# Rotary embedding and key doubling in front of the recurrent group norm, and four gate octets moved, in a two-layer hybrid decoder on one Trainium2 core

## The chip, the cores and the metric

The kernel runs on one core of one Trainium2 chip. The metric is the device time of one execution in microseconds; the time before is the median of three executions, 1780.99 us (1777.65 to 1786.28).

## The reference

A trunk of two decoder layers over 256 tokens of width 1024, in float32. Each layer is

```
h = RMSNorm(x);  [p_A | p_B | p_C | p_D] = h @ W_in
o_A = sparse attention(p_A)      compressed + selected blocks + window, each gated
o_B = causal pooling(p_B)
o_C = RWKV-7 time mixing(p_C)    delta-rule state per head, then a group norm
o_D = gated linear attention(p_D)
x += W_out( sum_i sigmoid(h Wg_i + bg_i) * (o_i Wb_i) )
x += CrossAttn(RMSNorm(x), RMSNorm(mem))
x += SwiGLU(RMSNorm(x)) on layer 0, top-2-of-8 expert SwiGLU on layer 1
```

The parts that the change touches are these. In the sparse attention, queries and keys are turned by a partial rotary embedding: of the 64 elements of a head, `t1` (0 to 7) and `t2` (8 to 15) become `t1*c - t2*s` and `t2*c + t1*s`. Keys and values for compression are cut into 15 blocks of 32 tokens at a stride of 16, go through a small network, and give compressed keys and values to which the queries attend; then come the attention over selected blocks and the one over the window. In the time mixing, the output of the scan passes a group norm per head: `y = (y - mean) * rsqrt(var + eps) * ln_g`, a bonus is added, and the result is multiplied by `g`. The gates of the merge, `sigmoid(h Wg_i + bg_i)`, need only `h` and the weights, so their products can be made at any point of a layer.

## The kernel before

The kernel is written engine by engine: one program for SyncE (SP), TensorE, ScalarE and VectorE, each a list of steps (`PLAN`: norm, project, rwkv, nsa, pool, gla, merge, norm, cross, norm, then ffn or moe) that runs in the written order and is tied to the others by semaphores. Nothing is scheduled by a planner: the order of the calls is the order on the engine. All weights lie in one stream in HBM, cut into slabs of three octets (an octet is 8 blocks of 128x128); SP loads slabs into a ring of four, and refills a place when TensorE's first product on the next slab raises `slab_read` (`first`, L612). TensorE thus has to use the octets in stream order.

Of the merge's gates, 24 blocks of 128 columns (six of eight column blocks for each of four branches) are made ahead of time, between the steps of the branches, to fill TensorE's waits. `gate(l, g)` (L692) makes number `g`: it waits until ScalarE has copied the gate before (`early_copied`), and runs 8 products of 128x128 by 256 tokens into bank 7. `copy_gate(l, g)` (L1476 ff.) empties the bank with the bias added. One such octet of the stream is called a gate octet here.

The places around the change, TensorE first:

- `rwkv` (L914): after four chunks of the scan, TensorE multiplies `rw_y` by the ones matrix for the mean (bank 0), runs `gate(l, 0)`, multiplies the squares `rw_y2` by ones for the variance (bank 1, L1038), and runs gates 1 to 3 (L1039).
- `nsa` (L739): it waits for `roped`, turns (transposes through the identity, L621) the queries into bank 0, the two kinds of keys into bank 1 and the doubled compression inputs `kc_dup` into banks 2 and 3, raises `nsa_turned`, waits for `kc_copied`, makes 32 compression products on `blocks` (each two matmul records, 128x32 weights), and then gates 4 to 7 with one small step of the compression behind each. Then the compressed probabilities are turned (`cmp_pturned`), TensorE waits for ScalarE's copy of them (`cmp_pcopied`, L1529), makes the compressed output, and goes through four units of attention (L810 ff.): scores of the next unit, gate 8+2n, the unit's probabilities turned, gate 9+2n, the unit's values. Gate 15 and the turned output close the step.
- VectorE: `rwkv` (L1968) copies and scales through the chunks, waits for ScalarE's copy of the mean, subtracts, squares, waits for the variance, takes root and reciprocal (a round through ScalarE), and makes `oT` (`rw_out`). `nsa` (L1838) doubles the compression inputs into `kc_dup` (L1844), applies the rotary embedding (L1852, six tensor_tensor operations of helper L1738), clears the pad of `blocks` (L1854, L1855), and after `nsa_turned` copies the turned inputs into `blocks` with eight copies (L1862).
- ScalarE: `rwkv` (L1567) and `nsa` (L1509) copy the same gates out of bank 7 in the same order (records of L1481), among the exponentials (L1498) and the copies of turned probabilities (L1507).

`arena` is one SBUF region in which the steps' tiles overlie each other (`Carve`). The recurrent step's long-lived tiles fill its first 6144 columns; the tiles of its group norm (`rw_y`, `rw_yc`, `rw_y2`, `rw_r`) follow at `work` = 6144.

In the trace one product in float32 is two matmul records, so an octet is 16 records.

## Time and profile before

| | us |
|---|---|
| median of three executions | 1780.99 |
| lowest, highest | 1777.65, 1786.28 |
| the profiled execution, its own time | 1777.27 |
| its span, first to last instruction | 1775.5 |
| TensorE busy | 1663.5 (94%) |
| VectorE busy | 588.2 (33%) |
| ScalarE busy | 446.5 (25%) |
| mean granted TensorE clock | 0.974 |

The busy shares are means over the whole span. The recurrent step's end and the sparse attention lie at about 154 to 248 us in layer 0 and 765 to 858 us in layer 1, the experts at 1065 to 1766 us. In rows of the timeline, "x16" counts the records that were merged into the row, and the bracket at the end gives the idle time of the engine before the row and the instruction that ended it. L600 is the helper through which all products go, L621 that of the turns.

### The profile page before, as it was taken

The page shows a single profiled execution, that of the slowest core. Times are in us where ns is not written, and L with a number is a line of the kernel's source. Part 1 is how long each engine was busy: PE and PEld are TensorE (multiplying, and loading weights), DVE is VectorE, ACT ScalarE, POOL GpSimd, SP SyncE. Part 2 cuts the span into 40 slices and gives each one's busy share as a digit, 9 for nine tenths or more (in the row PEclk, how much of TensorE's full clock was granted, in tenths as well). Part 3 has the DMA queues.
Part 4 walks back from the last instruction along what each step waited for, and adds up shares of the span by engine and source line. Part 5 has one row for each costly group of instructions (what it writes and reads, how often), then busy time and mean ns, then how long its engine had stood idle before and what let it go on. Part 6 is the DMA issues. An engine that isn't in the chain of part 4 may idle for free.

```text
span 1775.5 us, 31153 instructions
## 1 busy us (share of the span) xinstructions
PE 1663.5 (94%) x14012; PEld 1193.5 (67%) x14012; DVE 588.2 (33%) x999; ACT 446.5 (25%) x766; POOL 0.2 (0%) x4
## 2 busy tenths in 40 slices
PE   7998989998999899989899979999999999999997
PEld 6577778886999875777778755555555555555553
DVE  2543226624555425233365222211221222122211
ACT  2401333335333322013234321111111111112112
POOL 0000000000000000000000000000000000000000
PEclk9999999998999999999999969999999999999999
DMA  8212223342554422232234439998999899989991
GB/s 334 107 38 107 108 107 125 143 146 103 192 200 178 178 107 72 73 110 104 94 120 170 170 139 393 416 411 329 414 417 413 334 412 416 413 336 410 416 405 62
DMA packets 60949, 409.27 MB, mean 231 GB/s; under 512 B 4368, under 2 KB 4752, under 8 KB 27920
## 3 DMA queue, kind: packets, MB, share of 16 engines
q1 hardware_dynamic: 60528, 405.94, 58.4%
q8 instruction: 114, 1.87, 0.4%
q10 hardware_dynamic: 288, 1.31, 0.2%
q14 instruction: 19, 0.16, 0.0%
HBM read 406.19 MB, written 1.05 MB: 229 GB/s over the span
## 4 chain that ended last, share of the span: by engine, by line
PE 84%; DVE 6%; DMA 5%; ACT 4%; issue 1%; SPq 0%; DVEq 0%; ACTq 0%
PE ps L600 81%; PE ps L621 3%; DMA pairs_last<-stream 2%; DMA ring<-stream 2%; DVE arena L1738 2%; DVE arena L1735 1%; DVE arena L2121 0%; ACT arena L1481 0%; DVE x L1738 0%; ACT arena L1419 0%; DVE arena L1862 0%; ACT arena L1507 0%; DVE arena L1780 0%; DMA par<-params 0%; DVE gate_up_w L1738 0%
## 5 line engine op out<-in xcount | busy, mean ns | idle before, releaser
L600 PE MATMUL ps<-ring,arena 128*32 128x128 f32 (+3 forms) x3504 | 332.3, 376 | 15.8 <-DVE arena L1862 7.0
L1738 DVE TENSOR_TENSOR arena<-arena,ps 128x512 f32<-128x512 f32 (+3 forms) x190 | 110.9, 583 | 675.8 <-ACT arena L1696 528.3
L600 PE MATMUL ps<-hT,ring 128*128 128x256 f32 x1216 | 282.1, 389 | 4.3 <-ACT arena L1481 3.8
L600 PEld LDWEIGHTS ps<-ring,arena 128*32 128x32 f32 (+1 forms) x3504 | 175.2, 127 | 139.2 <-issue 79.2
L600 PEld LDWEIGHTS ps<-hT,ring 128*128 128x128 f32 x1216 | 232.0, 194 | 46.1 <-ACT arena L1481 10.5
L600 PE MATMUL ps<-h_parts,gate_up_w 128*128 128x256 f32 x1440 | 179.2, 284 | 6.2 <-DVE gate_up_w L1738 5.0
L600 PEld LDWEIGHTS ps<-h_parts,gate_up_w 128*128 128x128 f32 x1440 | 176.2, 191 | 10.6 <-issue 6.3
L600 PE MATMUL ps<-arena 64*64 64x64 f32 (+10 forms) x2160 | 160.8, 261 | 19.6 <-issue 4.8
L600 PE MATMUL ps<-pairs_first,arena 128*64 128x256 f32 (+3 forms) x1744 | 157.4, 369 | 1.7 <-DMA pairs_first<-stream 1.7
L600 PEld LDWEIGHTS ps<-arena 64*64 64x64 f32 (+4 forms) x2160 | 127.2, 151 | 47.0 <-issue 18.9
L600 PE MATMUL ps<-pairs_last,arena 128*64 128x256 f32 (+3 forms) x1600 | 153.4, 376 | 4.5 <-DMA pairs_last<-stream 3.7
L1696 ACT ACTIVATE arena<-ps 128x512 f32<-128x512 f32 x88 | 52.5, 597 | 395.3 <-PE ps L600 395.3
L600 PEld LDWEIGHTS ps<-pairs_first,arena 128*32 128x32 f32 (+1 forms) x1744 | 82.5, 123 | 58.9 <-issue 31.8
L600 PEld LDWEIGHTS ps<-pairs_last,arena 128*64 128x64 f32 (+1 forms) x1600 | 79.4, 125 | 60.3 <-issue 30.4
L621 PEld LDWEIGHTS ps<-con,arena 128*128 128x128 f32 (+3 forms) x354 | 49.0, 156 | 103.1 <-issue 49.5
L1738 DVE TENSOR_TENSOR gate_up_w<-ring,gate_up_w 128x1024 fp32r<-128x1024 f32 (+1 forms) x54 | 88.8, 1658 | 29.1 <-ACT gate_up_w L1408 16.0
L1699 ACT COPY arena<-ps 128x512 f32<-128x512 f32 x88 | 51.5, 586 | 181.0 <-PE ps L600 115.2
L621 PE MATMUL ps<-con,arena 128*128 128x128 f32 (+3 forms) x354 | 71.9, 318 | 23.3 <-DVE arena L1780 20.4
L600 PE MATMUL ps<-ring,hT 128*128 128x384 f32 x256 | 88.2, 499 | 4.7 <-ACT big L1469 4.4
L600 PEld LDWEIGHTS ps<-ring,hT 128*128 128x128 f32 x256 | 48.3, 193 | 41.1 <-ACT big L1469 8.1
L1481 ACT ACTIVATE arena<-ps,par 128x256 f32<-128x256 f32 x48 | 22.5, 472 | 165.9 <-PE ps L600 165.9
L600 PE MATMUL ps<-down_w,hid 128*128 128x512 f32 x264 | 63.4, 389 | 0.0
(248 smaller groups left out, 1213.7 us busy)
## 6 DMA issues: line engine op xcount, KB each, us to landing
ring<-stream SPq DMA_DIRECT2D x78, 1536.0 KB, 6.4
ring<-stream SPq DMA_DIRECT2D x44, 2048.0 KB, 15.7
pairs_last<-stream SPq DMA_DIRECT2D x22, 2048.0 KB, 14.9
pairs_first<-stream SPq DMA_DIRECT2D x22, 2048.0 KB, 15.6
ring<-stream SPq DMA_DIRECT2D x44, 1024.0 KB, 11.3
pairs_last<-stream SPq DMA_DIRECT2D x22, 1024.0 KB, 10.5
pairs_first<-stream SPq DMA_DIRECT2D x22, 1024.0 KB, 10.5
con<-consts SPq DMA_DIRECT2D x1, 2175.0 KB, 22.4
```

Source lines behind the costliest of these rows:

```text
L600: return pe.matmul(o, a, b, start=start, stop=stop, skip_group_check=True)
L621: return pe.transpose(o, i, conc("ident")[0:n, 0:n])
L1481: act.activation(early[:, j, i, :], bank(7)[:, half * 256:half * 256 + 256], ACT.Identity, bias=parc(l, "b_gate", 8 * i + j)).then_inc(ear ...
L1696: act.activation(pair_silu.rearrange("p (b h) f -> p b h f", b=2), gates, ACT.Silu)\
L1699: act.copy(pair_hidT.rearrange("p a b -> p (a b)"), bank(2)).then_inc(pair_copied, 1)
L1735: link(dve.reciprocal(a, a))
L1738: return dve.tensor_tensor(o, a, b, op)
```

## The change

VectorE's doubling of the compression inputs, its rotary embedding and the two small writes into `blocks` move from the head of `nsa` into `rwkv`, between the last chunk and the group norm, with a wait for the last chunk product (`seq_pe`) in front. The tiles `kc_dup`, the four rotary temporaries and `blocks` are moved into the first 6144 columns of the arena, over tiles that the chunks have done with, clear of the group norm's tiles. The variance goes to bank 5 instead of bank 1, which the key turns write.

On TensorE and ScalarE four gate octets move: 2 and 3 from the end of `rwkv` to behind the turns, in front of the wait for `kc_copied`; 8 from behind unit 1's scores to behind the turned compressed probabilities; 14 from in front of the last unit's turned probabilities to behind them. The order of the octets among themselves stays 0 to 15.

```diff
--- before.py
+++ after.py
@@ -245,11 +245,14 @@
         c = Carve()
         qT = c(2, SEQ)
         kT = c(2, SEQ)
+        kc_dup = c(TT, 4, 2, HD)
+        rope_a, rope_b, rope_c, rope_d = (c(2, 8, 8) for _ in range(4))
+        blocks = c(2, 16, 32)
+        assert c.at <= 6144, c.at
         prob = c(2, 4, SEQ)
         probT = c(8, P)
         att_tmp = c(4, HD)
         o_tm = c(TT, 4, HD)
-        blocks = c(2, 16, 32)
         folded = c(2, P)
         hid_c = c(2, 2 * N_CMP)
         hid_pe = c(2)
@@ -258,9 +261,7 @@
         kcT = c(N_CMP)
         cprob = c(2, 4, N_CMP)
         cprobT = c(8, P)
-        rope_a, rope_b, rope_c, rope_d = (c(2, 8, 8) for _ in range(4))
         gates = c(TT, 12)
-        kc_dup = c(TT, 4, 2, HD)
         c = Carve(D)
         ca_oT = c(2, SEQ)
 
@@ -751,6 +752,8 @@
                             m = turn(bank(2 + j)[:, (2 * g + tt) * P:(2 * g + tt + 1) * P],
                                      kc_dup[:, tt, 2 * j + g, :, :].rearrange("p a b -> p (a b)"))
                 m.then_inc(nsa_turned, 1)
+                for g in range(2, N_TAIL):
+                    gate(l, g)
                 pe.wait_ge(fill_copied, 10 * (l + 1))
                 pe.wait_ge(kc_copied, l + 1)
                 for j in range(2):
@@ -802,6 +805,7 @@
                 for h in range(8):
                     m = turn(bank(4, 2)[0:N_CMP, h * P:(h + 1) * P], cprob[:, h // 4, h % 4, :])
                 m.then_inc(cmp_pturned, 1)
+                gate(l, 8)
                 pe.wait_ge(cmp_pcopied, l + 1)
                 for h in range(8):
                     m = mm(bank(6)[:, h * HD:(h + 1) * HD], cprobT[0:N_CMP, h, :],
@@ -813,10 +817,10 @@
                         if n >= 1:
                             pe.wait_ge(score_max, u)
                         scores(u2, t2, keys(a2, t2))
-                    gate(l, 8 + 2 * n)
+                    if n in (1, 2):
+                        gate(l, 8 + 2 * n)
                     turn_probs(u, P * (tt + 1))
-                    if n < 3:
-                        gate(l, 9 + 2 * n)
+                    gate(l, 9 + 2 * n if n < 3 else 14)
                     if n == 0:
                         pe.wait_ge(cmp_added, l + 1)
                     else:
@@ -1035,9 +1039,8 @@
                 mm(bank(0), conc("ones"), rw_y.rearrange("p a b -> p (a b)")).then_inc(rw_pe, 1)
                 gate(l, 0)
                 pe.wait_ge(rw_dve, 7 * l + 7)
-                mm(bank(1), conc("ones"), rw_y2.rearrange("p a b -> p (a b)")).then_inc(rw_pe, 1)
-                for g in range(1, N_TAIL):
-                    gate(l, g)
+                mm(bank(5), conc("ones"), rw_y2.rearrange("p a b -> p (a b)")).then_inc(rw_pe, 1)
+                gate(l, 1)
 
             def merge(l):
                 pe.wait_ge(o_copied, 2 * l + 1)
@@ -1509,6 +1512,8 @@
             def nsa(l):
                 act.wait_ge(nsa_turned, l + 1)
                 act.copy(kT[:, :, :].rearrange("p a b -> p (a b)"), bank(1)).then_inc(kT_copied, 1)
+                for g in range(2, N_TAIL):
+                    copy_gate(l, g)
                 act.wait_ge(cmp_quarters, l + 1)
                 act.copy(folded.rearrange("p a b -> p (a b)"), bank(4)[:, 0:2 * P]).then_inc(cmp_folded, 1)
                 copy_gate(l, 4)
@@ -1529,8 +1534,11 @@
                 act.copy(cprobT[0:N_CMP, :, :].rearrange("p a b -> p (a b)"),
                          bank(4, 2)[0:N_CMP, :]).then_inc(cmp_pcopied, 1)
                 for n in range(4):
-                    copy_gate(l, 8 + 2 * n)
+                    if n < 3:
+                        copy_gate(l, 8 + 2 * n)
                     copy_probs(6 * l + n, P * (n % 2 + 1))
+                    if n == 3:
+                        copy_gate(l, 14)
                     if n < 3:
                         probs(6 * l + n + 1, P * ((n + 1) % 2 + 1))
                     copy_gate(l, 9 + 2 * n)
@@ -1609,8 +1617,7 @@
                 warm(ACT.Sqrt)
                 copy_gate(l, 0)
                 root(rw_r)
-                for g in range(1, N_TAIL):
-                    copy_gate(l, g)
+                copy_gate(l, 1)
 
             def merge(l):
                 if l == 0:
@@ -1837,22 +1844,6 @@
 
             def nsa(l):
                 dve.wait_ge(rw_out, l + 1)
-                dve.wait_ge(fill_copied, 10 * (l + 1))
-                if l == 0:
-                    dve.wait_ge(trig_done, 1)
-                for tt in range(TT):
-                    dve.tensor_copy(kc_dup[:, tt, :, :, :], spread(
-                        ptm[:, tt, TM_KC:TM_KC + 256].rearrange("p (a b) -> p a b", a=4), 2, 2))
-                heads = ptm[:, :, 0:512].rearrange("p t (h d) -> p t h d", d=HD)
-
-                def table(s):
-                    return spread(trig[:, s, 0:2, :], 2, 8)
-
-
-                rope(heads[:, :, :, 0:8], heads[:, :, :, 8:16], table(0), table(1),
-                     rope_a, rope_b, rope_c, rope_d).then_inc(roped, 1)
-                dve.memset(blocks[:, :, :, 31:32], 0.0)
-                dve.tensor_copy(blocks[:, :, :, 30:31], parc(l, "pe", 0, 32).rearrange("p (j k a) -> p j k a", j=2, a=1))
                 dve.wait_ge(nsa_turned, l + 1)
                 for j in range(2):
                     src = bank(2 + j).rearrange("p (g m a b) -> p a b g m", g=2, a=8, b=2)
@@ -2091,11 +2082,29 @@
                     dec = rw_ep[:, :, ch * C_RW + C_RW - 1:ch * C_RW + C_RW].broadcast_to([P, 2, HD])
                     tt_(new, new, dec, ALU.mult).then_inc(seq_dve, 1)
 
+                dve.wait_ge(seq_pe, 16 * (l + 1))
+                dve.wait_ge(fill_copied, 10 * (l + 1))
+                if l == 0:
+                    dve.wait_ge(trig_done, 1)
+                for tt in range(TT):
+                    dve.tensor_copy(kc_dup[:, tt, :, :, :], spread(
+                        ptm[:, tt, TM_KC:TM_KC + 256].rearrange("p (a b) -> p a b", a=4), 2, 2))
+                heads = ptm[:, :, 0:512].rearrange("p t (h d) -> p t h d", d=HD)
+
+                def table(s):
+                    return spread(trig[:, s, 0:2, :], 2, 8)
+
+
+                rope(heads[:, :, :, 0:8], heads[:, :, :, 8:16], table(0), table(1),
+                     rope_a, rope_b, rope_c, rope_d).then_inc(roped, 1)
+                dve.memset(blocks[:, :, :, 31:32], 0.0)
+                dve.tensor_copy(blocks[:, :, :, 30:31], parc(l, "pe", 0, 32).rearrange("p (j k a) -> p j k a", j=2, a=1))
+
                 dve.wait_ge(rw_act, 8 * l + 8)
                 link(tt_(rw_yc, rw_y, rw_r, ALU.subtract))
                 tt_(rw_y2, rw_yc, rw_yc, ALU.mult).then_inc(rw_dve, 1)
                 dve.wait_ge(rw_pe, 7 * l + 7)
-                rooted(rw_r, dve.tensor_scalar(rw_r.rearrange("p a b -> p (a b)"), bank(1), GN_EPS, None, ALU.add))
+                rooted(rw_r, dve.tensor_scalar(rw_r.rearrange("p a b -> p (a b)"), bank(5), GN_EPS, None, ALU.add))
                 link(tt_(rw_yc, rw_yc, rw_r, ALU.mult))
                 link(dve.scalar_tensor_tensor(out=rw_bonus, in0=rw_bonus, scalar=64.0, in1=v,
                                               op0=ALU.mult, op1=ALU.mult))
```

## Rows read from the trace of the kernel before

**Rows 1.** The page: busy us, share, instructions of each engine

```profile
PE 1663.5 (94%) x14012; PEld 1193.5 (67%) x14012; DVE 588.2 (33%) x999; ACT 446.5 (25%) x766; POOL 0.2 (0%) x4
```

**Rows 2.** Waits, the whole span: who waited for whom, us, times, longest

```profile
PE ps L600 <- DMA ring<-stream: 6.6, 4, 1.9
```

**Rows 3.** Timeline of layer 0, group norm to compression: start, us, engine, line, op

```profile
155.05 1.12 PE L600 MATMUL ps<-arena,con 128*128 128x512 f32 x2 [0.69 <-ACT arena L1606]
156.83 1.42 DVE L1738 TENSOR_TENSOR arena<-arena 128x512 f32<-128x512 f32 x2 [2.80 <-ACT arena L1608]
...
160.32 3.65 PE L600 MATMUL ps<-hT,ring 128*128 128x256 f32 x16
...
167.67 0.69 DVE L1738 TENSOR_TENSOR oT<-arena 128x512 f32<-128x512 f32 x1
168.39 0.77 DVE L1844 COPY arena<-big 128x512 f32<-128x512 f32 x2
...
168.82 3.72 PE L600 MATMUL ps<-hT,ring 128*128 128x256 f32 x16 [0.56 <-ACT arena L1481]
...
170.47 0.09 DVE L1854 MEMSET arena<- 128x32 f32 x1
...
173.25 1.04 PE L621 MATMUL ps<-con,arena 128*128 128x128 f32 x8
...
174.33 3.34 DVE L1862 COPY arena<-ps 64x240 f32<-64x240 f32 x8 [3.72 <-PE ps L621]
...
177.82 3.34 PE L600 MATMUL ps<-ring,arena 128*32 128x128 f32 x64 [3.52 <-DVE arena L1862]
```

**Rows 4.** Timeline of layer 0, compressed attention and unit 1

```profile
201.01 0.99 ACT L1529 COPY arena<-ps 15x1024 f32<-15x1024 f32 x1
202.05 3.43 PE L600 MATMUL ps<-arena 15*128 15x64 f32 x24 [2.11 <-ACT arena L1529]
...
205.41 4.99 PE L600 MATMUL ps<-hT,ring 128*128 128x256 f32 x16
205.59 1.22 DVE L1816 SCALAR_TENSOR_TENSOR arena<-ps,con 128x1024 f32<-128x1024 f32 x1 [0.75 <-PE ps L600]
...
208.10 0.17 DVE L1820 TENSOR_SCALAR stat<-stat 128x4 f32<-128x4 f32 x1
...
210.96 3.72 PE L600 MATMUL ps<-hT,ring 128*128 128x256 f32 x16
```

**Rows 5.** Timeline of layer 0, the last two units

```profile
231.55 0.51 ACT L1498 ACTIVATE arena<-arena,stat 128x256 f32<-128x256 f32 x1
...
233.43 0.19 ACT L1498 ACTIVATION_READ_ACCUMULATOR arena<-arena,stat 128x1 f32 x1
...
235.55 3.67 PE L600 MATMUL ps<-hT,ring 128*128 128x256 f32 x16
...
241.29 1.97 PE L600 MATMUL ps<-big,arena 128*128 128x64 f32 x16 [1.19 <-ACT arena L1507]
```

**Rows 6.** Timeline of layer 1, the same places

```profile
788.44 3.52 PE L600 MATMUL ps<-ring,arena 128*32 128x128 f32 x64 [3.52 <-DVE arena L1862]
...
816.03 5.17 PE L600 MATMUL ps<-hT,ring 128*128 128x256 f32 x16
```

**Rows 7.** Windows: stretch, us, busy per engine, granted clock, DMA share, GB/s

```profile
155.05:177.82 22.77, 18.12 (x85) 14.43 (x86) 13.93 (x28) 5.18 (x9) 0.00 (x0) 0.99 0.38 138
177.82:181.10 3.28, 3.28 (x65) 3.08 (x65) 0.57 (x1) 0.00 (x0) 0.00 (x0) 0.56 0.02 5
205.40:210.40 5.00, 5.00 (x20) 4.20 (x19) 2.61 (x3) 0.00 (x0) 0.00 (x0) 0.74 0.45 164
377.77:384.00 6.23, 6.04 (x35) 5.20 (x35) 0.92 (x3) 4.64 (x11) 0.00 (x0) 1.00 0.00 0
1065.00:1766.00 701.00, 686.60 (x7174) 379.37 (x7176) 130.11 (x219) 113.06 (x185) 0.00 (x0) 1.00 0.94 378
```

**Rows 8.** Timeline of the experts' stage, weight loads of 32 columns

```profile
1753.32 1.69 PEld L600 LDWEIGHTS ps<-ring,arena 128*32 128x32 f32 x64 [0.39 <-issue]
```

## The prediction

> **What bounds the kernel now.** I read the page first: TensorE is busy for 94% of a span of 1775.5 us [rows 1]. That is an average over different stages, so I split it. From 1065 us on (the experts of layer 1) the DMA engines are 0.94 busy; before that, the table of waits names no DMA for TensorE between the start of layer 0's recurrent branch and 1000 us: all four waits for the ring lie behind 1000 us [rows 2]. The expert stream starts only when layer 1's merge is done, and everything behind that point is ordered relative to it. So the recurrent branch and the attention of both layers lie on the path that sets the end, each microsecond one for one, and in them TensorE is the engine to follow: the chain is a string of octets (one gate octet is 16 matmul records, 3.72 us) broken by idle gaps. Next I read the timeline of those gaps, with the engine that ended each. Three are of interest, and each occurs once in each layer:
>
> - 3.52 us before the compression products (177.82 us), ended by VectorE's block copies of L1862 [rows 3].
> - 2.11 us before the compressed attention's output products (202.05 us), ended by ScalarE's copy of the turned probabilities [rows 4].
> - 1.19 us before the last unit's value products (241.29 us), ended again by ScalarE's copy of probabilities [rows 5].
>
> Layer 1 repeats all three at the same lengths, 610.6 us later (788.44 against 177.82); one of them stands [rows 6]. Two of the three have a second cost. The granted clock falls from 1.00 to 0.50 (from 2.4 to 1.2 GHz) behind the first two gaps: 177.82 to 181.10 us was run at 0.56, and in 205.40 to 210.40 us it averaged 0.74 [rows 7]. Gate octet 8, which lies there, took 4.99 us in layer 0 and 5.17 in layer 1 instead of 3.72 [rows 4, 6].
>
> **Part 1: rotary embedding and key doubling ahead of the group norm (VectorE).** The moved instructions run from 168.39 to 170.56 us; with the last small copy beside the memset, 2.24 us [rows 3]. They now start when the last chunk product is done, which was at 154.36 us: TensorE had been idle for 0.69 us when the ones product began at 155.05 [rows 3]. VectorE has nothing to do there, it sat idle for 2.80 us until ScalarE's copy of the means at 156.83 [rows 3]. So the block ends at about 154.41 + 2.24 = 156.65, some 0.2 us before the group norm needs the engine: cost 0. The new wait on the chunk products holds nothing that could have run earlier, as the group norm behind it needs those products too. If the cover is gone (the block takes longer in its new place), there is a second cover: VectorE's difference and square end at 158.25, and TensorE reaches the second ones product only when gate octet 0 is done, about 159.5, so the first 1.2 us of lateness cost nothing either. The bound from the other side is nothing below 0, since the group norm's start hangs on ScalarE's copy and not on VectorE.
>
> **Part 2: octets 2 and 3 behind the turns.** Before: octet 1 from 160.32 to 163.97; then 0.56 us idle, octet 2, 0.56 us idle, octet 3 (168.82 to 172.54), 16 turns until 174.29, 3.52 us idle [rows 3]. The 0.56 us are the wait for ScalarE to empty bank 7, since every octet writes there. After: octet 1 until 163.97, the turns directly (they need no bank 7, and the rotary embedding is done at about 156.5), 174.29 - 172.54 = 1.75 us, until 165.72. Bank 7 has been copied meanwhile, so octet 2 starts at once, until 169.44; 0.56 us; octet 3 until 173.72. VectorE's group norm isn't moved: it ends at 168.36 [rows 3], and the eight block copies of 3.34 us follow at once, since the turns are done: 171.74. TensorE arrives 2.0 us later than that, so the 3.52 us vanish and the compression products start at 173.7 instead of 177.82. **Gain 3.52 + 0.56 = 4.1 us.** ScalarE's order changes with it (kT copy, then the two bank copies), and what is queued behind its wait for the turns is only those copies and the fold, none due before. The octets stay in the order in which the stream holds them, so SP's queue keeps its order; the slab that octet 3 releases comes back 173.72 - 3.72 - 168.82, about 1.2 us later than before, against a ring four slabs deep on which no wait in this stretch hangs [rows 2].
>
> **Part 3: octet 8 behind the turned compressed probabilities.** Before: turns until 199.94, idle until 202.05 for the copy that began at 201.01 and took 0.99 us; octet 8 follows the output products and unit 1's scores [rows 4]. After: octet 8 fills the gap and 1.6 us more; the copy is long done. Its own bank wait is met (octet 7 was copied while the turns ran). **Gain 2.11 us**, plus 0.12 us that octet 9 waited for octet 8's bank copy (an estimate: the turns before it end at about 210.84, it starts at 210.96). What loses cover is the turn of unit 0's probabilities, whose exponentials ended before ScalarE's 201.01 copy [rows 4], so at no cost, and unit 1's softmax. It goes from VectorE's shift and maximum (205.59 to 208.27, 2.7 us) [rows 4] to ScalarE's four exponentials (2.1 us, as 231.55 to 233.62 in unit 3) [rows 5], and ScalarE copies octet 9's bank only behind them: ready 2.7 + 2.1 + 0.5 = 5.3 us from the end of the scores. TensorE asks for the bank for octet 10 after the turns, octet 9 (3.72), the value products and unit 2's scores, some 5.6 us by the same timeline (an estimate). A few tenths of margin: I take 0, bound 0.5 us a layer.
>
> **Part 4: octet 14 behind the last turns.** Unit 3's exponentials end at 233.62, before octet 13 does, so the turns can follow unit 2's value products at 235.6 without octet 14 between [rows 5]. ScalarE's copy of 1.0 us then runs beside the octet. **Gain 1.19 us**, and octet 15 finds its bank copied. The bank of the second ones product (1 to 5) is only there to keep bank 1 free for the turns and costs nothing: the same product and the same read.
>
> Idle time gained per layer: 4.08 + 2.23 + 1.19 = 7.50 us; two layers **15.0 us**. Bounds of this sum: 10 (part 3's tight spot and some lateness in part 2) to 15.5.
>
> **The clock.** If the low stretches go with the gaps that precede them, the work in them runs at the higher level. Compression products: 64 matmul records of 32 columns in 3.34 us at 0.56 [rows 3, 7]; in the experts' stage, at 1.00, 64 weight loads of that shape took 1.69 us [rows 7, 8]. So 1.6 us in layer 0, about the same in layer 1. Octet 8: 4.99 - 3.72 = 1.27 and 5.17 - 3.72 = 1.45 us; a further 0.2 us a layer for the end of unit 1's scores, an estimate from the 0.56 to 0.74 of these windows. Sum 1.6 + 1.6 + 1.27 + 1.45 + 0.4 = **6.3 us**. The low end is 0 (the low stretches stay, or others come), the high end is this, and I take the high end, as both low stretches begin right behind the two longest gaps; the 22.8 us before 177.82, with several gaps of 0.56 to 0.7 us and 16 turns in them, were granted 0.99 [rows 7].
>
> A rule of the Trainium skill speaks against that. First the rows: the stretch 377.77 to 384.00 us holds two lots of 8 turns of the norm and then the cross-attention's query products, and it was granted 1.00 [rows 7]. The Trainium skill (TensorE: Matmul & The Clock Gate, Part 4: PE-mode transpose) says that transposes don't keep the array's clock up as matmuls do. By that rule the 16 turns between octets 1 and 2 would act as a gap of their own, and the low clock would stay there; that is part of rival B.
>
> **The rivals.**
> A, the forecast: gaps and low stretches both go, 15.0 + 6.3 = 21.3 us. Chance 0.60.
> B, the gaps go, but low stretches of the same cost stand in the same or other places (behind the turns at 165.7, or in the output products, 24 short matmuls in a row). Gain 15.0 us, 1766. Chance 0.22.
> C, the wait is replaced: the VectorE block runs longer than 2.24 us because ScalarE copies and reads at the same time, the group norm ends late and TensorE waits for the block copies again, beyond the margins of 1.2 and 2.0 us; or ScalarE's queue of bank copies makes octets 3 and 10 wait. It takes 2 to 6 us a layer from the gain: total gain 9 to 17 with the clock; 1770. For it speaks only the 0.2 us of nominal margin; against it the 3.2 us of reserve behind that. Chance 0.13.
> D, slower: the work is packed more tightly and the clock falls more often in the stages after it, whose gaps are shifted. Now 205.40 to 210.40 us shows a price of about 1.3 us for one such stretch on an octet [rows 4, 7]; D outweighs the 15 us from some 12 new stretches on, a mean clock of about 0.965 instead of the 0.974 of the whole run. At 16 stretches it gives 1787. Against it: the long dense experts' stage holds 1.00 [rows 7]. Chance 0.05.
> That the change doesn't do what it says (roped late, so that the turns hold octets 2 and 3 up) would need 163.97 - 156.5 = 7.5 us of lateness, and is in C.
>
> **How the numbers follow.** The profiled execution took 1777.27 us, its span 1775.5. By A it becomes 1756.0. The median of the three runs shown is 1780.99, 3.7 above the profiled one, and my number is for the median: 1780.99 - 21.3 = 1759.7, rounded to 1759.5. A's own range is 1755 to 1764. The range that should hold 8 in 10 reaches over B and C's centre, 1752 to 1770, its low end being the profiled execution's level with a little more gain. A measurement of this kernel can tell about 0.5%, 8.9 us, from no change; faster means under 1772.1. A and B lie there, and half of C: 0.60 + 0.22 + 0.06 = 0.88. C's rest and a little of D are within 0.5%: 0.08. Slower: 0.04.
>
> **What would show it.** After the change the timeline should show the moved VectorE block in the former gap ahead of the group norm, the group norm starting at the same distance from the chunk products (2.8 us), turns directly behind octet 1, no idle time before the compression products, block copies that end some 2 us before them, octet 8 at 3.72 us beside ScalarE's copy, and the last value products directly behind octet 14. The granted clock should be 1.00 in the compression products, which then take about 1.7 us. From the start of the rotary block to the pooling products each layer should be 10.6 us shorter, and nothing behind should change its length. The forecast is wrong if the low clock turns up again there (B), if the block copies still end the wait (C), or if the merge, the feed-forward or the experts get longer.

## The result, and the profile after

| | before | after |
|---|---|---|
| median (4 runs each) | 1779.65 us | 1750.93 us (1747.14 to 1759.44) |
| ratio, 95% interval | | 0.9839 (0.9807 to 0.9872) |
| profiled execution, its span | 1777.27, 1775.5 | 1747.82, 1746.0 |
| mean granted TensorE clock | 0.974 | 0.981 |

The changed kernel is 1.6% faster, 28.7 us by the medians; forecast were 21.3 us less and a range of 1752 to 1770 us. The forecast of 1759.5 us was counted from 1780.99, the median of three executions; with the fourth the median before is 1779.65. A second comparison (below) gives 0.9843 (0.9817 to 0.9868). The sign and the order of size were right; the gain was larger than forecast, and the median lies 1 us below the range.

The page after, the line that answers to [rows 1]: TensorE is busy 13 us less in all, although it makes the same 14012 products.

```profile
PE 1650.6 (95%) x14012; PEld 1183.9 (68%) x14012; DVE 588.3 (34%) x999; ACT 446.5 (26%) x766; POOL 0.2 (0%) x4
```

The timeline after, layer 0, from the mean's ones product to the compression products, answers to [rows 3] (start, us, engine, line, op, idle before):

```profile
151.64 0.77 DVE L2090 COPY arena<-big 128x512 f32<-128x512 f32 x2 [0.38 <-PE ps L601]
...
152.28 1.13 PE L601 MATMUL ps<-arena,con 128*128 128x512 f32 x2 [0.69 <-ACT arena L1614]
...
154.06 1.42 DVE L1745 TENSOR_TENSOR arena<-arena 128x512 f32<-128x512 f32 x2 [0.20 <-ACT arena L1616]
...
157.55 3.65 PE L601 MATMUL ps<-hT,ring 128*128 128x256 f32 x16
...
161.04 1.04 PE L622 MATMUL ps<-con,big 128*128 128x128 f32 x8
...
162.79 3.62 PE L601 MATMUL ps<-hT,ring 128*128 128x256 f32 x16
...
165.62 3.34 DVE L1853 COPY arena<-ps 64x240 f32<-64x240 f32 x8
166.44 0.47 ACT L1484 ACTIVATE arena<-ps,par 128x256 f32<-128x256 f32 x1 [2.87 <-PE ps L601]
...
166.97 3.72 PE L601 MATMUL ps<-hT,ring 128*128 128x256 f32 x16 [0.56 <-ACT arena L1484]
...
170.62 1.95 PE L601 MATMUL ps<-ring,arena 128*32 128x128 f32 x64
```

The rotary block (from L2090) fills VectorE's gap to 0.20 us, and the group norm's subtraction starts 1.78 us behind the ones product, as before (156.83 against 155.05). The turns (L622) stand directly behind octet 1. The block copies (L1853) end at 168.96, 1.66 us before the compression products at 170.62, which have no idle time ahead and take 1.95 us instead of 3.34.

The same for the compressed attention and the last unit, against [rows 4] and [rows 5]:

```profile
191.19 3.62 PE L601 MATMUL ps<-hT,ring 128*128 128x256 f32 x16
...
192.43 0.99 ACT L1534 COPY arena<-ps 15x1024 f32<-15x1024 f32 x1
194.74 3.06 PE L601 MATMUL ps<-arena 15*128 15x64 f32 x24
...
198.22 3.62 PE L601 MATMUL ps<-hT,ring 128*128 128x256 f32 x16
...
222.71 1.04 PE L622 MATMUL ps<-con,arena 128*128 128x128 f32 x8
223.59 3.62 PE L601 MATMUL ps<-hT,ring 128*128 128x256 f32 x16
227.04 1.89 PE L601 MATMUL ps<-big,arena 128*128 128x64 f32 x16
```

ScalarE's copy (L1534) now runs beside octet 8, which takes 3.62 us; the value products (227.04) follow octet 14 at once. The windows of these stretches after, against [rows 7] (stretch, us, busy per engine, granted clock, DMA): both were run at 1.00.

```profile
170.62:172.50 1.88, 1.88 (x65) 1.69 (x64) 0.00 (x0) 0.47 (x1) 0.00 (x0) 1.00 1.01 431
191.19:198.20 7.01, 7.01 (x46) 5.87 (x45) 0.97 (x2) 2.70 (x10) 0.00 (x0) 1.00 0.61 224
```

Where the 29.5 us of the two spans went shows in a table of stages, cut at the start of the same product in each trace. All figures are in us. A low-clock stretch is a piece of the trace in which TensorE's granted clock is 0.50; the brackets give how much of the stage lay in such stretches.

| stage | before | after | difference |
|---|---|---|---|
| start to the mean's ones product, layer 0 | 155.05 (6.8) | 152.28 (0) | -2.8 |
| **to the pooling products, layer 0** | 92.83 (6.8) | 81.28 (0) | **-11.55** |
| pooling and linear attention, layer 0 | 47.47 (0) | 47.47 (0) | 0 |
| merge up to the output products, layer 0 | 54.66 (3.4) | 53.16 (0) | -1.5 |
| output products to layer 1's ones product | 415.67 (23.9) | 418.96 (30.7) | +3.3 |
| **to the pooling products, layer 1** | 93.01 (6.8) | 81.28 (0) | **-11.7** |
| pooling and linear attention, layer 1 | 47.47 (0) | 47.47 (0) | 0 |
| merge up to the output products, layer 1 | 54.32 (3.4) | 53.02 (0) | -1.3 |
| output products to the experts | 99.31 (34.1) | 98.45 (30.7) | -0.9 |
| experts and end | 715.71 (7.6) | 712.66 (4.4) | -3.05 |

So 23.3 us lie where the change is, and 6.2 us in stages whose code is untouched. What these 6.2 us are was the question for the runs.

### The profile page after: what moved, and what is told of

Same layout as the page of the kernel before. It is cut to its first block, busy times and chain, and to the rows that moved or that the text cites. A ratio compares the mean times of both kernels' runs of the same rounds, so it can differ in the third digit from the quotient of the medians.

```text
span 1746.0 us, 31155 instructions
## 1 busy us (share of the span) xinstructions
PE 1650.6 (95%) x14012; PEld 1183.9 (68%) x14012; DVE 588.3 (34%) x999; ACT 446.5 (26%) x766; POOL 0.2 (0%) x4
## 4 chain that ended last, share of the span: by engine, by line
PE 85%; DVE 6%; DMA 5%; ACT 3%; issue 1%; SPq 0%; DVEq 0%; ACTq 0%
PE ps L601 81%; PE ps L622 3%; DMA pairs_last<-stream 2%; DMA ring<-stream 2%; DVE arena L1745 2%; DVE arena L1742 1%; DVE arena L2130 0%; DVE x L1745 0%; ACT arena L1422 0%; DVE arena L1787 0%; ACT arena L1484 0%; DMA par<-params 0%; DVE gate_up_w L1745 0%; ACT arena L1510 0%; DVE arena L2072 0%
## 5 line engine op out<-in xcount | busy, mean ns | idle before, releaser
L601 PEld LDWEIGHTS ps<-h_parts,gate_up_w 128*128 128x128 f32 x1440 | 173.5, 188 | 10.6 <-issue 6.3
L622 PEld LDWEIGHTS ps<-con,arena 128*128 128x128 f32 (+3 forms) x354 | 48.2, 155 | 103.3 <-issue 50.1
L622 PE MATMUL ps<-con,arena 128*128 128x128 f32 (+3 forms) x354 | 71.4, 316 | 23.3 <-DVE arena L1787 20.4
L601 PE MATMUL ps<-oT,ring 128*128 128x256 f32 x256 | 57.2, 381 | 1.5 <-DVE oT L1956 1.5
```

The lines of the kernel that those rows point to most:

```text
L601: return pe.matmul(o, a, b, start=start, stop=stop, skip_group_check=True)
L622: return pe.transpose(o, i, conc("ident")[0:n, 0:n])
```

## The experiments

All were compared with the kernel before, on the same chip. "Alone" means that the order of the work is otherwise that of the kernel before; the tiles' places in the arena and bank 5 for the variance are those of the changed kernel in all these versions. "The stretch" means that from the mean's ones product to the pooling products, given for layer 0 and layer 1. The code cuts show the lines that matter, with `...` for what is left out.

**The changed kernel again.**

> The changed kernel once more, to part what the change gives from what varies. In the first profiled execution the two stretches from the mean's ones product to the pooling products were 11.55 and 11.7 us shorter (23.2 in all, 21.3 forecast), but the span was 29.5 us shorter: 6.3 us lie in stages that the change doesn't touch (low-clock stretches in the recurrent steps and the merge, waits for the experts' slabs). Theory 1 (chance): the two stretches are again 23 us shorter, the other 6 us lie elsewhere or are gone, and the median of more runs goes to about 1757 (-23). Theory 2 (the change shortens later stages too): the 28 us gain comes back, and the same untouched stages are shorter again.

Measured: 1748.82 us against 1778.19, ratio 0.9843 (0.9817 to 0.9868). The two stretches are 81.28 and 81.28 us, the merges 52.76 and 53.13 us without a low-clock stretch. The gain comes back whole, so theory 1 (the rest was chance, and the gain falls to 23 us) fails. Of the rest, the merges repeat in both layers (1.2 to 1.9 us each), and so does the short start (152.35 us); the stage behind layer 0's merge is back at 415.92 us.

**The rotary block alone.** All octets are where they were. Against the changed kernel:

```diff
                 mm(bank(5), conc("ones"), rw_y2...).then_inc(rw_pe, 1)
-                gate(l, 1)
+                for g in range(1, N_TAIL):
+                    gate(l, g)
```

The same holds on ScalarE, and octets 2, 3, 8 and 14 are back at their old places.

> Only the rotary block ahead of the group norm (and bank 5); all octets where they were. Theory of the forecast: the turns still begin behind octet 3 at 172.5 us and the block copies behind them, so the 3.52 us gap stays: change 0 (within 2 us). Rival (VectorE's lateness was the cause of the gap): the 2.2 us come off each layer, -4.4 us.

Measured: 1780.43 us, ratio 1.0018 (0.9997 to 1.0038): nothing; the stretches are 93.07 and 93.06 us. The block copies still start only when the turns behind octet 3 are done. VectorE had waited 3.72 us for them before [rows 3]; now it waits 6.04:

```profile
169.50 1.04 PE L622 MATMUL ps<-con,big 128*128 128x128 f32 x8
...
171.52 3.34 DVE L1848 COPY arena<-ps 64x240 f32<-64x240 f32 x8 [6.04 <-PE ps L622]
...
175.01 3.50 PE L601 MATMUL ps<-ring,arena 128*32 128x128 f32 x64 [3.59 <-DVE arena L1848]
```

**Octets 2 and 3 alone.** The rotary block goes back behind `rw_out`, and octets 8 and 14 to their old places. Against the changed kernel:

```diff
             def nsa(l):
                 dve.wait_ge(rw_out, l + 1)
+                dve.wait_ge(fill_copied, 10 * (l + 1))
+                ...
+                rope(...).then_inc(roped, 1)
                 dve.wait_ge(nsa_turned, l + 1)
```

> Octets 2 and 3 behind the turns, but the rotary block behind the group norm as before. Theory of the forecast: the turns wait from 163.97 to about 170.5 us for the rotary block, then come 1.75 us of turns and 8.0 us of octets, so the compression products start 2.5 us later than before in each layer; with the low clock moved from the compression products to the turns and octet 2 the change is +4 to +8 us. Rival (the octets' place alone is what counts): -8 us or more.

Measured: 1791.19 us, ratio 1.0053 (1.0029 to 1.0078), slower by some 9 us by the ratio, a little more than the 4 to 8 expected. The stretches are 97.27 and 97.15 us, +4.4 and +4.1. TensorE waits 6.57 us for the rotary block, and the turns behind that run at the low clock (1.97 and 1.92 us for eight of them instead of 1.04):

```profile
179.61 1.97 PE L622 MATMUL ps<-con,big 128*128 128x128 f32 x8 [6.57 <-DVE big L1742]
181.37 1.92 PE L622 MATMUL ps<-con,arena 128*128 128x128 f32 x8
```

Neither half gains anything by itself: one gains nothing, the other loses.

**Both together, without octets 8 and 14.**

> Rotary block and octets 2 and 3 moved, octets 8 and 14 where they were. From the trace of the changed kernel: 4.43 us earlier at the compression products and 1.38 less in them, 5.8 us a layer, -11.6 us. The forecast's own terms were 4.1 + 1.6, -11.4. Rival (the parts overlap, so that one half gives nearly all): -20 us or near 0.

Measured: 1768.86 us, ratio 0.9937 (0.9914 to 0.9960), -11 us; the stretches are 87.02 and 86.98 us, 5.8 and 6.0 less. This is as expected.

**Octet 8 alone.**

```diff
                 m.then_inc(cmp_pturned, 1)
+                gate(l, 8)
                 ...
-                    gate(l, 8 + 2 * n)
+                    if n in (1, 2, 3):
+                        gate(l, 8 + 2 * n)
```

> Only octet 8 behind the turned compressed probabilities; the rest of the kernel before (and bank 5). From the trace of the changed kernel the stretch from those turns to octet 9 is 4.16 us shorter a layer (12.06 against 7.90): -8.3 us. The forecast's terms were 2.11 + 0.12 + 1.3 to 1.45 + 0.2, that is -7.7. If the low clock in octet 8 was not the gap's doing but the doing of the 24 short output and score records, it stays, and the change is -4.5 us.

Measured: 1770.13 us, ratio 0.9964 (0.9944 to 0.9985), -6 us; the stretches are 90.28 and 90.46 us, only 2.55 less each, where 4.16 were expected. Octet 8 itself is at full clock (3.62 us), but a low stretch has turned up 40 us behind it, after the 1.19 us gap, and now lies on octet 15:

```profile
237.16 2.07 PE L601 MATMUL ps<-big,arena 128*128 128x64 f32 x16 [1.19 <-ACT arena L1510]
239.02 5.30 PE L601 MATMUL ps<-hT,ring 128*128 128x256 f32 x16
```

That gap had carried no low stretch before. This is rival B's mechanism, seen in a part of the change; in the whole change octet 14 has closed that gap too.

**Octet 14 alone.**

> Only octet 14 behind the last turned probabilities. The forecast said 1.19 us a layer, the trace of the changed kernel shows 1.48 us: -3.0 us (-2.4 by the forecast). Rival: octet 15 then waits for ScalarE's copy of bank 7, and nothing is gained, 0.

Measured: 1772.14 us, ratio 0.9974 (0.9951 to 0.9997), -4.6 us. The stretches are 91.55 and 91.51 us, 1.3 and 1.5 less, and both merges are 53.14 us without a low stretch, -1.2 to -1.5 each. So this small part brings the merges' gain with it.

**The gaps filled with products.** The kernel before, with work of no use added (nothing of the result changes):

```diff
+                for kc in range(7):
+                    mm(bank(5)[:, 0:256], conc("causal", 0, P), hT[:, kc, :])
                 pe.wait_ge(fill_copied, 10 * (l + 1))
                 pe.wait_ge(kc_copied, l + 1)
...
                 m.then_inc(cmp_pturned, 1)
+                for kc in range(4):
+                    mm(bank(6)[:, 0:256], conc("causal", 0, P), hT[:, kc, :])
                 pe.wait_ge(cmp_pcopied, l + 1)
```

> The kernel before with work added and nothing moved: 7 products of 128x128 by 256 columns, of no use, in the gap ahead of the compression products and 4 in the gap behind the turned compressed probabilities, into banks that nobody reads then. Theory (the gaps bring the low clock): TensorE no longer idles, the two low stretches a layer go, the compression products take 1.9 us instead of 3.3 to 3.5 and octet 8 takes 3.7 instead of 5.0 to 5.2, so the kernel gets faster by about 6 us though it does more. Rival (the low clock comes from the shape of the work there, or by chance): 0, or slower by what the added products overrun.

Measured: 1773.68 us, ratio 0.9960 (0.9939 to 0.9982), -7 us by the ratio, with more work and no order changed. The stretch is 89.81 us in both layers against 92.83 and 93.01. The added products (182.35, 206.61), and what follows at full clock:

```profile
182.35 3.19 PE L600 MATMUL ps<-hT,con 128*128 128x256 f32 x14
186.04 1.96 PE L600 MATMUL ps<-ring,arena 128*32 128x128 f32 x64 [0.50 <-DVE arena L1866]
...
206.61 1.89 PE L600 MATMUL ps<-hT,con 128*128 128x256 f32 x8
208.89 3.06 PE L600 MATMUL ps<-arena 15*128 15x64 f32 x24 [0.39 <-ACT arena L1533]
211.87 3.72 PE L600 MATMUL ps<-hT,ring 128*128 128x256 f32 x16
```

The compression products take 1.96 us instead of 3.34 and octet 8 3.72 instead of 4.99, although TensorE still waits in both places (0.50 and 0.39 us). The gaps' second cost, the clock, is thus measured by itself: 3.0 us in layer 0 and 3.2 in layer 1, where the forecast had 3.1 and 3.25.

**The gaps filled with transposes.** The same two places of the kernel before, with 26 and 14 transposes (`turn(...)`) in place of the products.

> As the kernel with added products, but the gaps are filled with transposes through the identity (26 and 14 of 128x128). If transposes keep the clock as products do: -6 us as there. If they count as a gap, as the Trainium skill has it (TensorE: Matmul & The Clock Gate, Part 4: PE-mode transpose), the two low stretches a layer stay where they were and the change is about 0.

Measured: 1771.94 us, ratio 0.9959 (0.9941 to 0.9976). The stretch is 89.81 us in both layers, the same as with products, although TensorE had done nothing but transposes from 169.58 to 174.33 us:

```profile
169.58 1.04 PE L621 MATMUL ps<-con,big 128*128 128x128 f32 x8
170.45 1.04 PE L621 MATMUL ps<-con,arena 128*128 128x128 f32 x8
171.33 3.00 PE L621 MATMUL ps<-con,hT 128*128 128x128 f32 x26
175.01 1.96 PE L600 MATMUL ps<-ring,arena 128*32 128x128 f32 x64 [0.69 <-DVE arena L1866]
```

and the window of the compression products is granted 1.00:

```profile
175.01:176.80 1.79, 1.79 (x64) 1.69 (x64) 0.58 (x1) 0.00 (x0) 0.00 (x0) 1.00 0.00 0
```

Here transposes keep the clock up as products do. The Trainium skill (TensorE: Matmul & The Clock Gate, Part 4: PE-mode transpose) says that the full clock doesn't engage for such work. These float32 transposes were followed by 1.00 and go against it; the measurement decides.

**The merges: the changed kernel with the pooling step later.** Five useless products stand in front of the pooling step:

```diff
             def pool(l):
+                for kc in range(5):
+                    mm(bank(6)[:, 0:256], conc("causal", 0, P), hT[:, kc, :])
                 pe.wait_ge(o_copied, 2 * l + 1)
```

> The changed kernel with 5 useless products of 256 columns ahead of the pooling step, about 2.3 us of work of which 0.7 us fill a wait: 1.6 us more a layer. The question is the merge: it took 54.3 to 54.7 us in the seven traced merges of the kernel before and its near relatives and held one low-clock stretch, and 52.8 to 53.2 us without one wherever octet 14 is moved. Theory 1 (only when the merge's own gap comes, against the chip's count, decides): moved by 1.6 us the merge may fall back to 54.5 us, and the whole loses 3.2 + 3 = 6 us. Theory 2 (the tighter attention keeps the merge's clock up): the merge stays at 53 us, loss 3.2 us.

Measured: 1758.01 us, ratio 0.9895 (0.9868 to 0.9922), about 9 us slower than the changed kernel by the ratios, where 6 or 3.2 were expected. The products delay the pooling by 1.42 us (stretches of 82.70 us in both layers). Both merges have their low stretch again; that of layer 0 takes 54.31 us (293.59 to 347.90). Below is the first half of its gate products, with the window from their start, for the kernel before, the changed one and this one:

```profile
319.99 13.14 PE L600 MATMUL ps<-h_parts,gate_up_w 128*128 128x256 f32 x96 [2.41 <-DVE gate_up_w L1738]
319.99:324.00 4.01, 4.01 (x21) 4.01 (x22) 3.26 (x3) 0.00 (x0) 0.00 (x0) 0.58 0.00 0
```

```profile
305.67 11.63 PE L601 MATMUL ps<-h_parts,gate_up_w 128*128 128x256 f32 x96 [2.41 <-DVE gate_up_w L1745]
305.67:309.67 4.00, 4.00 (x33) 4.00 (x34) 3.62 (x4) 0.87 (x2) 0.00 (x0) 1.00 0.00 0
```

```profile
318.22 13.06 PE L601 MATMUL ps<-h_parts,gate_up_w 128*128 128x256 f32 x96 [2.40 <-DVE gate_up_w L1747]
318.22:322.20 3.98, 3.98 (x22) 3.98 (x23) 3.26 (x3) 0.00 (x0) 0.00 (x0) 0.63 0.00 0
```

The idle gap ahead of them is the same 2.4 us in all three; only in some does the clock fall behind it. That speaks for theory 1: when the merge comes decides, and not how tightly the attention is packed. In the traces of all versions the count is plain. There is a low stretch in 16 of 16 merges where octet 14 isn't moved, and in both of this run. There is none in 8 of 8 where it is moved and nothing is delayed (the changed kernel twice, octet 14 alone, and the version with octet 2 between the turns, below). The run with the late rotary block, below, has one in layer 0 and none in layer 1, with the same code and stretches ahead that differ by 0.2 us.

Two things are not shown. What in the time of arrival decides is left open. And the trace of this run began with a start stage of 163.4 us, as none of the eight merges without a low stretch did. In the eight traces where octet 14 isn't moved, starts of 152, 155 and 164 us all go with low stretches in the merges, so the start isn't likely to be the cause; but no trace has the delay without the long start.

**The rotary block made late.** The changed kernel, with 14 more key doublings on VectorE, each linked to the next:

```diff
+                for i in range(14):
+                    link(dve.tensor_copy(kc_dup[:, i % 2, :, :, :], spread(...)))
                 for tt in range(TT):
                     dve.tensor_copy(kc_dup[:, tt, :, :, :], spread(
```

> The changed kernel with 14 more copies of the key doubling on VectorE in the moved block, about 0.42 us each, 5.9 us: what the place ahead of the group norm costs once its cover is gone. The forecast named two reserves, 0.2 + 1.2 us until TensorE waits for the squares, and 2.0 us (measured 1.7) at the block copies. Theory 1 (TensorE itself stands still at the second ones product, so the second reserve doesn't help): 5.9 - 1.4 = 4.5 us a layer, +9 us, +12 with a low-clock stretch behind each gap. Theory 2 (the reserves add up): 2.8 us a layer, +6 us.

Measured: 1765.53 us, ratio 0.9948 (0.9923 to 0.9973); the stretches are 88.03 and 87.80 us, 6.75 and 6.5 more than in the changed kernel.

```profile
154.85 6.43 DVE L2090 COPY arena<-big 128x512 f32<-128x512 f32 x14 [0.39 <-PE ps L601]
...
163.43 1.41 DVE L1745 TENSOR_TENSOR arena<-arena 128x512 f32<-128x512 f32 x2
...
164.89 1.85 PE L601 MATMUL ps<-arena,con 128*128 128x512 f32 x2 [4.82 <-DVE arena L1745]
166.54 4.62 PE L601 MATMUL ps<-hT,ring 128*128 128x256 f32 x16
```

Counted from the mean's ones product, the subtraction starts 6.16 us later than in the changed kernel (7.94 against 1.78), and the second ones product 4.99 us later (9.40 against 4.41). The difference of 1.17 us is the cover that the forecast put at 1.2. The rest of the 6.75 us is the low clock on the second ones product and octet 1 (1.85 and 4.62 us for 1.02 and 3.65). This bears out theory 1: TensorE stands still itself, so the reserve at the block copies doesn't help. The forecast had added that reserve to the first two.

**A version meant to be faster: octet 2 between the turns.** Against the changed kernel:

```diff
                 for a, at in enumerate((TM_KS, TM_KW)):
                     ...
+                gate(l, 2)
                 for j in range(2):
                     ...
                 m.then_inc(nsa_turned, 1)
-                for g in range(2, N_TAIL):
-                    gate(l, g)
+                gate(l, 3)
```

> A version meant to beat the changed kernel: octet 2 stands between the eight turns of queries and keys and the eight of the doubled inputs, octet 3 behind the latter, so that ScalarE's copy of bank 7 is hidden each time. It takes the 0.56 us wait ahead of octet 3 away: the turns end 3.6 us later (about 166.5 us on the changed kernel's scale), the block copies begin then instead of at 165.62 and end at 169.9, and octet 3 ends at about 170.1. Expected: 0.5 us less a layer, -1 us against the changed kernel (about 1.62% faster than before instead of 1.57%), within its noise; the row to see is no idle time ahead of octet 3. Rival: the block copies end too late and a gap of up to 0.5 us opens ahead of the compression products, 0.

Measured: 1752.51 us, ratio 0.9871 (0.9845 to 0.9898). The stretch is 80.66 us in both layers, 0.62 less than in the changed kernel, and no product waits any more between octet 1 and the compression products:

```profile
163.60 1.04 PE L622 MATMUL ps<-con,big 128*128 128x128 f32 x8
164.47 3.62 PE L601 MATMUL ps<-hT,ring 128*128 128x256 f32 x16
167.93 1.04 PE L622 MATMUL ps<-con,arena 128*128 128x128 f32 x8
168.80 3.62 PE L601 MATMUL ps<-hT,ring 128*128 128x256 f32 x16
172.56 1.95 PE L601 MATMUL ps<-ring,arena 128*32 128x128 f32 x64
```

The whole time can't tell 1.2 us from nothing: its interval overlaps that of the changed kernel.

**The kernel before again.**

> The kernel before once more for a second trace, nothing changed. Expected: the two stretches from the mean's ones product to the pooling product at 92.8 to 93.1 us each with two low-clock stretches, the merge at 54.5 us with one, and other numbers of low-clock stretches in the recurrent steps ahead.

Measured: one execution, 1773.74 us. Stretches 92.84 and 93.01 us, merges 54.63 and 54.67, the start up to the ones product 155.24: alike to 0.4 us, apart from the experts, which are 3.5 us shorter (712.2). Other numbers of low-clock stretches were expected ahead; the start has two, as before.

That start stage is where the traces of all versions differ most. Its code is the same in all kernels up to the last 0.6 us, and its length in the fourteen traces falls into three groups: about 152.2 us with no low-clock stretch in the record (five traces, both of the changed kernel among them), about 155 with 6.8 us at the low clock (five, both of the kernel before among them), and about 164 with 23.9 us of it (four: both kernels of octets 2 and 3 without 8 and 14, the filled products and the delayed pooling). Windows over its end show the clock: 0.94 in the kernel before, 1.00 in the changed one, 0.78 with the rotary block and octets 2 and 3:

```profile
100.00:155.00 55.00, 51.64 (x528) 40.48 (x528) 13.14 (x35) 2.50 (x5) 0.00 (x0) 0.94 0.16 58
```

```profile
100.00:155.00 55.00, 51.52 (x555) 40.47 (x552) 16.68 (x48) 4.04 (x7) 0.00 (x0) 1.00 0.17 59
```

```profile
108.00:163.00 55.00, 52.41 (x320) 38.39 (x315) 7.67 (x22) 1.92 (x4) 0.00 (x0) 0.78 0.16 58
```

## Why the prediction came out as it did

**The bound and the path** were right: the 11.8 us by which the rotary block and octets 2 and 3 shorten the two stretches came off the whole as 11 us by the ratio, and the stages of pooling and linear attention in between kept 47.47 us to the hundredth.

**Part 1** was right at cost 0: alone it measures 0 (1.0018), and the trace shows 0.20 us left of VectorE's gap. Its second cover is 1.2 us, as forecast. The third, which the text of the rivals put behind it (2.0 us at the block copies), doesn't count when TensorE itself waits (4.82 us in the run with the late block).

**Part 2** forecast 4.1 us and 1.6 us for the clock; measured are 4.43 (from the ones product to the compression products, 22.77 against 18.34) and 1.38. The 1.6 came from the time of 64 weight loads, 1.69 us; the products themselves take 1.95 at full clock. **Part 3** forecast 2.11 + 0.12 and, for the clock, 1.27 + 0.2, so 3.70; measured 4.16 (from the turned probabilities to octet 9). Octet 8 went from 4.99 to 3.62 us and the output products with the scores from 3.43 to 3.06. Unit 1's bank wait came out at nothing, as taken. **Part 4** forecast 1.19, measured 1.48. The stretch of layer 0 thus gave 11.55 us, against 10.6. The gaps of parts 2 and 4 are short by 0.3 us each, as the sum took the end of one group of products to be the start of the next; in the trace a group starts 0.1 to 0.2 us before the one ahead ends, wherever no wait parts them, so each wait that goes gives that overlap back as well. Over two layers the stretches gave 23.3 us against 21.3, 2 us more.

**The clock** was the right mechanism and of the right size: filling the gaps with useless products gives 3.0 us in the stretch, 3.1 were forecast. One reading of the rows was inexact: the second low stretch doesn't begin right behind its gap but 2.5 us after it, inside the output products that start at 202.05 us (window of TensorE alone, kernel before):

```profile
204.00:205.00 1.00, 1.00 (x9) 0.80 0.00 0
```

**The step that failed** is the sentence that nothing behind should change its length, a term that the forecast put at nothing. Both merges lost a low stretch (1.2 to 1.9 us each, some 3 us in all), in all four traced merges of the changed kernel; the forecast had named shifted gaps in later stages only as a way to lose. The second miss is the 2 us by which parts 2 to 4 were sized too small, most of it the overlap of neighbours. The forecast plus these two terms is 26 us, inside both intervals (0.9839: 23 to 34 us; 0.9843: 23 to 33 us). What is left up to 28 or 29 us isn't settled. Both traces of the changed kernel had the short start, both of the kernel before the one of 155 us. These 2.8 us can't be the change's work, as kernels with the old order also have the short start (the rotary block alone, the filled transposes) and kernels with the new one the longer ones. How many of the untraced executions had which start isn't known; as far as it favoured the changed kernel, the gain is luck.

**The range** was too narrow for the same reason. Its low end allowed for a little more gain, but neither for a gain behind the change nor for a start stage that takes from 152 to 164 us with the same code.

**Rival B** was seen, but only in a part: with octet 8 alone the low stretch moved to the next gap. **Rival C**'s wait (block copies late) never came, with 1.66 us to spare. **Rival D**, more low clock in the stages behind, didn't decide: the mean clock rose. One trace of the changed kernel does show it in one stage, from layer 0's output products to layer 1's ones product (+3.3 us, 30.7 us at the low clock instead of 23.9). The second trace doesn't (415.92 us), and in the fourteen traces this stage takes 415 to 416 us in seven and 419 to 420 in seven, with old and new orders in both groups.

## What to carry to other kernels

A gap of TensorE has two prices, its length and the work behind it that is run at half clock; price both, and count the overlap of neighbours, which comes back when a wait goes. Two moves can be worth nothing or a loss by themselves and a gain together: ask of each what would then be the last to arrive, as here the rotary block for the octets and the turns for the rotary block. And when time is taken out of a stage, the gaps of later stages meet the clock differently, for better or worse; a range needs a term for that, with the spread of untouched stages over several traces as a measure. Where a gap can't be closed, useless products in it can pay.

## What the runs showed of the hardware

- Work of no use made the kernel faster: 11 products a layer in two gaps, ratio 0.9960 (0.9939 to 0.9982).
- Float32 transposes hold the clock as products do: TensorE made nothing else for 4.75 us (169.58 to 174.33), and the window of the next products was granted 1.00.
- A gap of the same length (1.19 us ahead of the last value products, 2.4 us in the merge) is followed by the low clock in some kernels and not in others. In the merge, the two traces of the kernel before agreed in this, and so did the two of the changed kernel. With a delay of 1.42 us ahead (in a trace whose start was 11 us longer too) the low clock was back.
- The same code, up to the first ones product, took 152.2, 155 or 164 us from one trace to another, in step with 0, 6.8 or 23.9 us at the low clock.
